# ScalarE rounds a weight unit behind the gate logarithms of each GLA head; VectorE masks the last head ahead of the early remainders

## What was changed

ScalarE's rounding of unit u + 4 moves, for the four units that hold the stage G_Z, from ahead of the unit's steps to behind them. VectorE takes the early remainders at the step in which the last head is masked, behind the masks, and no longer at step 8 of unit 68, ahead of them.

```diff
 GLA_AT = gla_stages()
+Z_UNITS = {u for (u, _), todo in GLA_AT.items() if G_Z in [stage for _, stage in todo]}
 SCORES_AT = (UNITS.index(("dk0", 2)), KT // 2)
+SCORES_LO_AT = next(at for at, todo in GLA_AT.items() if (N_GLA - 1, G_SCORES) in todo)
...
             for u in range(NU):
-                if u - 1 not in SPLIT_FIRST:
+                if u - 1 not in SPLIT_FIRST and u not in Z_UNITS:
                     hi(u + AHEAD)
...
+                if u in Z_UNITS:
+                    hi(u + AHEAD)
                 if u == MEM_SPREAD_AT:
                     copy_mem_factors()
...
                     for h, stage in GLA_AT.get((u, k), ()):
                         gla(h, stage)
-                    if (u, k) in (SCORES_AT, LAST_SCORES_AT):
+                    if (u, k) in (SCORES_LO_AT, LAST_SCORES_AT):
                         scores_lo((u, k) == LAST_SCORES_AT)
```

## The computation

```
proj = rmsnorm(x) @ w_in                       # dq, dk, dv, gq, gk, gv, g_lr, mq, gate
a = dilated_attention(dq, dk, dv, rel_bias)    # 12 heads of 64
log_alpha = log_sigmoid(g_lr @ w_gate2 + b) / 16
o_gla = gla(gq, gk, gv, log_alpha)             # 4 heads: k 128, v 256, chunks of 64
o_mem = memory_attention(mq, mem)              # 4 heads of 64
y = (concat(a, o_gla, o_mem) * silu(gate)) @ w_out
out = x + rmsnorm(y)
# in a GLA head: b = cumsum(log_alpha) in the chunk
#   A = (q * exp(b)) @ (k * exp(-b)).T, causal mask, then A @ v, and the state of earlier chunks
```

## Baseline

| | before |
|---|---|
| median of 3 runs | 682.34 us (679.59 to 684.08) |
| profiled execution | 681.24 us |
| span of its slowest core, core 5 | 679.5 us |
| spans of cores 0, 3, 6, 7 | 677.2, 675.7, 674.4, 677.0 us |
| TensorE busy | 641.9 us, 94% of the span |
| ScalarE, VectorE, GpSimd busy | 354.8, 275.6, 390.4 us |
| one `lo` on GpSimd, one `hi` on ScalarE | 1343 ns, 623 ns |
| TensorE, granted clock 128 to 136 us and 136 to 160 us | 0.79 and 1.00 |
| TensorE's wait ahead of L1523, cores 0 to 7 | 0.3, 0.3, 0.3, 0.6, 1.2, 2.8, 2.3, 3.2 us |

### One profiled run, no edit

The page is one execution under the profiler, slowest core; times in us unless marked ns, Lnnn a source line. Parts: engine busy times, 40 slices in busy tenths (PEclk is TensorE's granted clock), DMA queues, the critical chain, the costliest instruction groups (busy, mean ns, idle before and its releaser), DMA issues.

```text
span 679.5 us, 10556 instructions; the slowest of 8 cores (670.8 to 679.5 us)
## 1 busy us (share of the span) xinstructions
PE 641.9 (94%) x3874; PEld 570.8 (84%) x3874; DVE 275.6 (41%) x473; ACT 354.8 (52%) x675; POOL 390.4 (57%) x333
## 2 busy tenths in 40 slices
PE   4898999899989999999999999999989999999894
PEld 3687988688878888888899989999979999989672
DVE  3798635435662222222402322411224243342687
ACT  4788646536854444444543645546454343343574
POOL 1443335546746566666555566567775576666473
PEclk9999999999989999999999999999989999999898
DMA  7998347876525555555544445546546443455681
GB/s 216 303 288 274 86 107 158 192 195 169 165 71 166 168 172 173 171 166 174 171 141 145 153 154 170 171 123 197 170 130 178 127 124 101 139 147 191 187 262 62
DMA packets 65350, 113.18 MB, mean 167 GB/s; under 512 B 11687, under 2 KB 17895, under 8 KB 65300
## 3 DMA queue, kind: packets, MB, share of 16 engines
q1 hardware_dynamic: 62608, 106.51, 53.1%
q0 software_dynamic: 2000, 4.79, 2.4%
q10 hardware_dynamic: 692, 1.22, 0.6%
HBM read 111.39 MB, written 6.99 MB: 174 GB/s over the span
## 4 chain that ended last, share of the span: by engine, by line
PE 78%; DVE 6%; ACT 6%; DMA 5%; issue 3%; SPq 1%; POOL 0%; DVEq 0%; ACTq 0%
PE ps L1471 23%; PE ps L1424 5%; PE ps L1425 5%; PE ps L1426 5%; PE ps L1406 4%; PE ps L1382 4%; PE ps L1381 4%; PE ps L1380 4%; PE ps L1410 4%; PE ps L1407 4%; DMA xtb<-in_x_t 3%; ACT w_hi L699 2%; DMA w_raw<-in_w_units 2%; PE ps L1601 1%; PE ps L1592 1%
## 5 line engine op out<-in xcount | busy, mean ns | idle before, releaser
L625 POOL TENSOR_TENSOR w_lo<-w_raw,w_hi 128x512 fp32r<-128x512 f32 x237 | 313.3, 1343 | 210.1 <-ACT w_hi L699 208.5
L699 ACT ACTIVATE w_hi<-w_raw 128x512 fp32r<-128x512 f32 (+1 forms) x314 | 187.3, 623 | 157.3 <-PE ps L1426 49.0
L1471 PE MATMUL ps<-hTa_hi,w_hi 128*128 128x352 f32 (+1 forms) x352 | 94.4, 350 | 1.5 <-DVEq L1072 1.3
L1001 DVE TENSOR_TENSOR w_lo<-w_raw,w_hi 128x512 fp32r<-128x512 f32 x61 | 57.3, 943 | 85.5 <-ACT w_hi L699 85.4
L1471 PE MATMUL ps<-hTa_lo,w_hi 128*128 128x352 f32 (+1 forms) x352 | 89.2, 335 | 0.0
L1424 PE MATMUL ps<-w_hi,hTa_hi 128*128 128x256 f32 x288 | 81.7, 284 | 0.6 <-POOL w_lo L625 0.5
L1471 PE MATMUL ps<-hTa_hi,w_lo 128*128 128x352 f32 (+1 forms) x320 | 81.0, 335 | 0.0
L1425 PE MATMUL ps<-w_lo,hTa_hi 128*128 128x256 f32 x288 | 80.5, 280 | 0.0
L1426 PE MATMUL ps<-w_hi,hTa_lo 128*128 128x256 f32 x288 | 80.4, 279 | 0.0
L1471 PEld LDWEIGHTS ps<-hTa_hi,w_hi 128*128 128x128 f32 x352 | 58.9, 193 | 7.2 <-DVE vhl L1108 1.7
L1471 PEld LDWEIGHTS ps<-hTa_lo,w_hi 128*128 128x128 f32 x352 | 59.4, 192 | 0.0
(11 more groups left out here) (252 smaller groups left out, 1210.4 us busy)
## 6 DMA issues: line engine op xcount, KB each, us to landing
w_raw<-in_w_units SPq DMA_DIRECT2D x274, 256.0 KB, 3.3
w_raw<-in_x_units SPq DMA_DIRECT2D x32, 256.0 KB, 2.8
xta<-in_x_t SPq DMA_DIRECT2D x16, 384.0 KB, 7.2
bias_tables<-bias_rows SPq DMA_DIRECT2D x12, 320.0 KB, 7.0
over_v<-in_w_units SPq DMA_DIRECT2D x14, 256.0 KB, 4.0
w_raw<-in_w_units SPq DMA_DIRECT2D x16, 192.0 KB, 8.2
tab<-bias_tables POOLq DMA_DIRECT2D x12, 256.0 KB, 3.6
xtb<-in_x_t SPq DMA_DIRECT2D x16, 128.0 KB, 9.2
```

Of the source, the lines that this page charges most:

```text
L625: pool.tensor_tensor(low(u), raw(u), r32(w_hi[:, u % PARTS, :]), ALU.subtract).then_inc(lo_pool, 1)
L699: act.activation(dst[:, 0:n], src[:, 0:n], ACT.Copy).then_inc(hi_done, 1)
L1471: mm = pe.matmul(out_, wt, (thi, tlo)[part], start=first and n == 0 and opens, stop=final and n == len(passes) - 1 and closes)
```

## Expected

TensorE was taken to bound the stretch. Core 5: 4.3 + 4.2 - 4.8 - 1.4 = 2.3 us shorter; core 0: 0.3 + 4.2 - 6.2 = 1.7 longer; hence 681.8 us, between 678 and 685.5.

## Timing with the edit

New time over old: 1.0104, so slower.

The changed kernel takes 687.86 us (median of 15 runs, 684.13 the fastest) against 680.13 us before (15 runs, 676.58 the fastest). The ratio is 1.0104, with a 95% interval of 1.0081 to 1.0127: slower by 1%, about 7 us. The medians count every run, the ratio only those in which no die ran at a lowered clock.

The account below looks back on a forecast made before the run.

Parts of the forecast that it names:

- no change: Whole kernel: the slowest core hardly changes, time within 1%, chance 0.94.
- Head 1, the wait for the late transfer of unit 47: Logarithms going before unit 47's rounding remove TensorE's wait at the query transposition: core 5 gains 4.3 us, core 0 0.3.
- Head 2, the new wait for unit 54: Unit 54, rounded behind the logarithms, makes TensorE idle 3.3 us, a loss of 4.8 us with the clock.
- Head 3, the new wait for unit 65, and the masks taken first: Unit 65's later remainder costs 1.4 us; last head's masks going first save 4.2 us on every core, clock loss included.
- Head 0: At head 0 the later rounding has room, so nothing is lost.
- m0: the step that failed: Early remainders, now behind the masks, still end about 1.5 us before m0 needs them; no term in the sum.
- The slowest core: Core 5 gets 2.3 us shorter, near 677; core 0 gets 1.7 us longer, near 679; the slowest hardly changes.
- The way to a slower end: New idles at units 54 and 65 on a slowest core without head 1 wait, m0 waiting 2 us: 687 us.

## Looking back

### Why the prediction was wrong

What was forecast: a time within 1%, 681.8 us, between 678 and 685.5, which was 0.5 us less than the 682.34 us known before. Measured: 687.86 us, a ratio of 1.0104. The main cause is that ScalarE rounds unit 54 behind head 2's gate logarithms: TensorE then waits 3.6 us for the unit's low part and runs at half clock behind it, 5.5 us in the mean of the eight cores (5.1 to 6.5). With this rounding alone moved the kernel took a ratio of 1.0067; with it alone put back the changed kernel fell from 1.0104 to 1.0027. That loss was in the forecast, with 4.8 us. What turned "no change" into 1% slower is m0, the first section behind the heads, which the forecast had called safe: 4.1 us in the mean, of which the sum held nothing. No other term missed by more than 1.3 us.

**Head 1, the wait for the late transfer of unit 47: mechanism right, size too large.** The logarithms now run before that transfer has landed, and the query transposition waits on no core. The forecast was 4.3 us on core 5; its stretch from head 1's to head 2's gate product went from 27.47 to 24.41 us, 3.1 us. On six of eight cores, core 5 among them, 1.2 us were lost again, because the scores of head 1 now wait for VectorE's keys. On core 2 VectorE's product for the decayed queries (128x384) took 3.99 us, where its shortest took 0.56, exactly while GpSimd ran three low parts back to back (timelines of VectorE, then GpSimd):

```profile
132.76 3.99 DVE L1210 TENSOR_TENSOR qv<-qv,fac 128x384 f32<-128x384 f32 x1
```

```profile
132.52 3.81 POOL L627 TENSOR_TENSOR w_lo<-w_raw,w_hi 128x512 fp32r<-128x512 f32 x3
```

GpSimd's end at 136.33; VectorE's ends 0.4 us later. The same product took 3.96 to 3.99 us on each of the six cores that wait, and 1.47 and 0.56 us on the two that don't. The Trainium skill, "SBUF — State Buffer", section "SBUF: two separate sides", says that a VectorE instruction with two SBUF inputs and a GpSimd instruction that reads SBUF exclude each other for a whole instruction; the trace agrees, and shows that the loser can wait through three instructions (3.99 us beside 3.81). With only unit 47's rounding moved the kernel took a ratio of 0.998 (0.9957 to 1.0003): a gain in the trace, unproven in the time.

**Head 2, the new wait for unit 54: right, a little small.** Forecast 4.8 us (3.3 idle, 1.5 clock), measured 5.55 in the mean (about 3.6 idle, 2.0 clock). The granted clock was 0.50 of full from 154 to 158 us and 0.68 from 158 to 162 on the slowest core, and 1.00 after that. The Trainium skill, "TensorE: Matmul & The Clock Gate", section "What's actually happening", describes the throttled state as the default, which activity releases; the trace agrees on this core, where the clock came back with unbroken work behind the idle.

**Head 3, the new wait for unit 65, and the masks taken first: right.** The forecast set 1.4 us of new wait against 4.2 us saved, 2.8 us shorter. Unit 65 does wait 1.5 us, and the wait of 2.7 us for the masks is gone. The stretch from head 3's gate product to m0 got 1.75 us shorter; 0.85 us of idle right ahead of m0 lie in it, which belong to m0 below, and without them it is 2.6 us. With VectorE's part of the change alone the stretch went from 29.73 to 26.17 us, or 4.4 us shorter without that idle.

The two terms hold only together, though. With ScalarE's part alone this stretch did not grow by 1.4 us, it fell by 1.2, to 28.52: the idle ahead of unit 65 gives VectorE time to finish the masks, their wait was 1.45 us, no longer 2.7, and the clock did not fall behind it. Masking first on top of that brought only another 0.5 us, to 27.98 (1.4 without the idle ahead of m0).

**Head 0: not quite the room that was forecast.** Nothing was to be lost there. TensorE waits 0.35 us for a low part, and the stretch is 0.5 us longer.

**m0: the step that failed.** The forecast said that the early remainders (the low parts of the first three heads' scores), now behind the masks, end about 1.5 us before m0 needs them, and its sum had nothing for m0. On core 1 they end at 205.80 us, and TensorE had reached m0 at 205.35, which is its start less the wait of 0.85 (timeline of VectorE in the changed kernel, core 1):

```profile
197.71 5.97 DVE L1249 SCALAR_TENSOR_TENSOR at_lo<-mix,small,at_hi 128x384 fp32r<-128x384 f32 x4
203.60 2.20 DVE L1249 SCALAR_TENSOR_TENSOR at_lo<-at_b,small,at_hi 128x384 fp32r<-128x384 f32 x4
```

They took 8.1 us, where the forecast had 7.5. And m0 itself comes earlier, since the clock loss behind the masks is saved too: 7.0 us after the start of the transposition (198.37 to 205.35). In the kernel before it was 8.4 us on core 5 (196.13 to 204.51, m0's first matmul):

```profile
204.51 0.39 PE L1380 MATMUL ps<-at_hi,w_hi 128*128 128x512 f32 x1
```

Behind the early remainders stand those of the last head, which end at 207.87 us, 1.7 after m0's start; m0 waits 0.85 us until the first of them is there. Then comes a chain that wasn't in the sum at all: VectorE evacuates dk0 (takes that section's results out of PSUM) only behind the remainders, ScalarE's part of the evacuation waits for VectorE, and the rounding of unit 77 stands behind it in ScalarE's order. In order of time on core 1 of the changed kernel, from the chain of waits:

```profile
197.80 10.07 DVE at_lo L1249 x16
207.87 0.44 DVE kTn L1121
...
208.39 0.40 ACT kT_hi L792
...
209.18 0.62 ACT w_hi L701
...
209.87 1.28 POOL w_lo L627
...
211.20 0.50 PE ps L1384
```

m0's second unit waits 1.96 us, and on some cores the clock falls behind it (granted clock from 211 to 213 us: 0.50 on core 0, 1.00 on core 2). The stretch from m0 to dv0 took 134.7 us on three cores and 136.2 on five, 132.4 before. That is 3.3 us lost, and 4.1 with the 0.85 us ahead of m0, which is why VectorE's part alone came out at a ratio of 1.0001 and, on top of ScalarE's part, made the kernel slower, from 1.0058 to 1.0104. With unit 77 rounded ahead of that evacuation the wait of 2.0 us was gone, but m0 then waited 1.9 us for the remainders instead of 0.85.

**The slowest core.** The forecast set a core that had waited at head 1 (2.3 us shorter) against one that hadn't (1.7 longer). From head 0's gate product to dv0 core 5 grew by 3.4 us (236.02 to 239.43) and core 0 by 7.5 (232.12 to 239.60). The direction between the two was right, the level of both was too low by nearly 6 us. On core 0, 4.7 of the 5.8 us are m0's, with the idle ahead of it; head 0 and head 2 have 0.5 each and head 3 0.3, less 0.2 gained at head 1.

**The other side.** The way to a slower end was named with 687 us: new idles ahead of units 54 and 65 on a core with no wait at head 1, and m0 waiting 2 us as well. The waits came nearly so, but on every core, and m0's by another way: 0.85 us until the early remainders and the first of the last head's were there, and 1.96 for the low part of unit 77, held up by dk0's evacuation, where that way had 2 us for the early remainders. The chance given to slower by over 1% was 0.03, which was too small.

### What to carry to other kernels

When an operation is put behind another in an engine's order, everything behind that other inherits its waits too: follow each engine's order on past the moved piece until the next point where the bounding engine takes something from it. Savings on waits in series don't add up, since an idle before a wait can shorten it (masking first won 3.6 us alone, 0.5 on top of the other half); take the saving of the second with the first already in place. Move only the instance that profits: here one of four roundings stood behind a late transfer, and no wait of TensorE for the low parts of the other three stood in the kernel before. Even that one, moved alone, shows its gain in the trace and not surely in the time.

### What the runs showed of the hardware

- What an idle of TensorE costs beyond itself varied from core to core. Behind idles of 1.45 and 1.52 us the granted clock stayed at 1.00. Behind 1.96 us, in front of m0's second unit, the stretch lost a further 0.3 us on three cores and 1.9 us on five (134.66 and 136.21, less 132.36 and 1.96). With unit 54 alone moved, the wait of 2.7 us for the masks was the same on all cores, but head 3's stretch took 28.1 us on five and 29.6 on three; in the kernel before none was under 29.4. Behind 3.57 us the changed kernel lost a further 1.5 to 2.9 us (28.40 to 29.79, less 23.33 and 3.57). With ScalarE's part alone, one core had an idle of 3.54 us at the same place and lost only 0.2 us beyond it (27.11, less 23.33 and 3.54), with a granted clock of 1.00 throughout, from 149 to 164 us.
- VectorE and GpSimd, both reading two SBUF operands, held each other up in two ways: taking turns (four remainders in 5.97 us beside four low parts in 5.99 us, against 2.20 us for the next four with GpSimd idle), or VectorE waiting through three GpSimd instructions in a row (3.99 us).
